# A hybrid decoder step on eight cores: token scales on a fourth of the columns per 32-row group, and an opening in fourths

## The diff under test

The sum of squares is written as four blocks of columns into four groups of 32 partitions, so root and reciprocal run on 128 partitions x 96 columns; four matmuls against a constant that picks one row of a group (`x_spread`) spread the result again over all partitions, into PSUM, and the scalings read it there. The modulation weights are loaded and multiplied in fourths of the model columns, in the same 8 loads of 1 MB, and a matmul against a selecting constant puts scale and shift of two k into 8 columns of one bank. The first six products have a bank each and run k by k between the fourths; matmuls of a constant on itself stand between (`keep_busy`). The loads of the first three projection weights are issued earlier, the third weight is split ahead of the loop, the second piece's square, sum and root stand later in the order of jobs, and its eight rows are scaled at jobs 8 and 9 (before: two rows each at jobs 6 to 9). Low parts of the row units come one job later.

```diff
-ADA_BUFS, ADA_ROWS, KH = 4, 2, KT // 2
+ADA_BUFS, ADA_ROWS, KH = 4, 4, KT // 2
+QUARTERS, KQ = 4, KT // 4
+PAIRED = 2 * PTILES
...
+        RS0 = PIECE // 4
+        MOD0 = RS0 + PIECE
+        scales = lambda p: bank(7 if p else 4)[:, RS0:RS0 + PIECE]
         f32 = lambda ap: ap.bitcast(F32)
+        product_out = lambda n: bank(n if n < PAIRED else n % 3)[:, 0:2 * E]
+        turned_out = lambda i: bank((6, 7, 6, 3, 6, 3)[i] if i < PAIRED else 5 + i % 2)[:, 0:2 * E]
+        turned_at = lambda n: (6, 6, 7, 8, 8, 9)[n] if n < PAIRED else n + TURN
...
+        small_at = {n + 1: [SMALLS.index(u) for u in splits_at[n] if u in SMALLS] for n in splits_at}
+        lows_at = {}
+        for n in sorted(splits_at):
+            for u in splits_at[n]:
+                lows_at.setdefault(n + (u in SMALLS), []).append(u)
...
-        THIRD_AT = 2
-        SQUARE_AT = (1, 9, 18)
-        SUM_AT = (4, 11, 22)
+        SQUARE_AT = (2, 9, 18)
+        SUM_AT = (7, 11, 22)
         ROOT_AT = tuple(n + 1 for n in SUM_AT)
-        PARTS_AT = {at + 1 + i: (p + 1, (2 * i, 2 * i + 1)) for p, at in enumerate(ROOT_AT) for i in range(KT // 2)}
-        GATE_LOAD = {3: range(GATE_BUFS), 7: range(GATE_BUFS, 2 * GATE_BUFS), 11: range(2 * GATE_BUFS, KT)}
-        GATE_RUN = {6: range(GATE_BUFS), 10: range(GATE_BUFS, 2 * GATE_BUFS), 14: range(2 * GATE_BUFS, KT)}
+        PARTS_AT = {8: (1, range(0, 4)), 9: (1, range(4, KT))}
+        PARTS_AT.update({at + 1 + i: (p + 2, (2 * i, 2 * i + 1)) for p, at in enumerate(ROOT_AT[1:]) for i in range(KT // 2)})
+        GATE_LOAD = {3: range(GATE_BUFS), 9: range(GATE_BUFS, 2 * GATE_BUFS), 12: range(2 * GATE_BUFS, KT)}
+        GATE_RUN = {9: range(GATE_BUFS), 12: range(GATE_BUFS, 2 * GATE_BUFS), 14: range(2 * GATE_BUFS, KT)}
...
+        ada_out = lambda quarter: bank(6)[:, quarter % 2 * 2 * P:(quarter % 2 + 1) * 2 * P]
...
+                load(0)
+                sp.dma_start(const[:, :], t["const"]).then_inc(const_in, 16)
+                sp.dma_start(vec[:, :], t["vec"]).then_inc(vec_in, 16)
                 for k in range(ADA_BUFS):
                     load_ada(k)
-                sp.dma_start(const[:, :], t["const"]).then_inc(const_in, 16)
-                sp.dma_start(vec[:, :], t["vec"]).then_inc(vec_in, 16)
-                load(0)
+                load(1)
                 for k in range(ADA_BUFS, 2 * ADA_BUFS):
                     load_ada(k)
-                load(1)
+                load(2)
                 sp.dma_start(gains[:, :, :].rearrange("p g e -> p (g e)"), t["k_gain"]).then_inc(gains_in, 16)
                 sp.dma_start(gain_rows[:, :], t["gain_rows"]).then_inc(gains_in, 16)
                 load_x(1)
-                load(2)
                 load_x(2)
                 load_x(3)
...
-                    nc.scalar.activation(rsx[:, 0:n], bank(7)[:, 0:n], ACT.Sqrt, bias=roots[:, 0:1], scale=1.0 / D).then_inc(x_ms, 1)
+                    nc.scalar.activation(rsx[:, 0:n // 4], bank(7)[:, 0:n // 4], ACT.Sqrt, bias=roots[:, 0:1], scale=1.0 / D).then_inc(x_ms, 1)
...
-                def first_highs(half):
-                    act.wait_ge(x_normed, half + 1)
-                    act.wait_ge(mod_ready, 2 * half + 2)
-                    for k in range(half * KH, (half + 1) * KH):
-                        nc.scalar.activation(hi_piece(0, k), x_piece(0, k), ACT.Identity, bias=addT[:, k, 0:1], scale=mulT[:, k, 0:1]).then_inc(h_hi, 1)
+                def first_highs(quarter):
+                    for k in range(quarter * KQ, (quarter + 1) * KQ):
+                        act.wait_ge(h_scaled, k + 1)
+                        nc.scalar.activation(hi_piece(0, k), x_piece(0, k), ACT.Copy).then_inc(h_hi, 1)
...
+                weights_hi(0)
                 x_root(0)
                 first_highs(0)
-                weights_hi(0)
                 first_highs(1)
                 weights_hi(1)
+                first_highs(2)
+                first_highs(3)
+                weights_hi(2)
...
-                        weights_hi(2)
...
-                            act.wait_ge(k_rs, i - 2)
+                            act.wait_ge(kst_ready, i - 2)
...
-                    nc.vector.reciprocal(rsx[:, 0:n], rsx[:, 0:n]).then_inc(x_rs, 1)
+                    nc.vector.reciprocal(rsx[:, 0:n // 4], rsx[:, 0:n // 4]).then_inc(x_rs, 1)
 
                 def h_parts(p, ks):
 
                     if ks[0] == 0:
-                        dve.wait_ge(x_rs, p + 1)
-                        dve.wait_ge(mod_ready, 4)
+                        dve.wait_ge(x_spread_done, p + 1)
+                        dve.wait_ge(mod_ready, 2 * QUARTERS)
...
-                        nc.vector.scalar_tensor_tensor(rows_k, rows_k, mulT[:, k, 0:1], prompt(rsx[:, 0:n].unsqueeze(1), p), ALU.mult, ALU.mult).then_inc(h_scaled, 1)
+                        nc.vector.scalar_tensor_tensor(rows_k, rows_k, mulT[:, k, 0:1], prompt(scales(p)[:, 0:n].unsqueeze(1), p), ALU.mult, ALU.mult).then_inc(h_scaled, 1)
...
-                    nc.vector.tensor_tensor(x_raw[:, ks, 0:PIECE], x_raw[:, ks, 0:PIECE], like_piece(rsx[:, 0:PIECE], 0, KH), ALU.mult).then_inc(x_normed, 1)
-
-                def first_parts(half):
-
-                    ks = range(half * KH, (half + 1) * KH)
-
-                    def lows(k):
-                        dve.wait_ge(h_scaled, k + 1)
-                        nc.vector.tensor_tensor(lo_piece(0, k), x_piece(0, k), f32(hi_piece(0, k)), ALU.subtract).then_inc(h_lo, 1)
-                    dve.wait_ge(mod_ready, 2 * half + 2)
+                    nc.vector.tensor_tensor(x_raw[:, ks, 0:PIECE], x_raw[:, ks, 0:PIECE], like_piece(scales(0), 0, KH), ALU.mult).then_inc(x_normed, 1)
+
+                def first_parts(quarter):
+
+                    ks = range(quarter * KQ, (quarter + 1) * KQ)
+
+                    dve.wait_ge(mod_ready, 2 * quarter + 2)
+                    dve.wait_ge(x_normed, quarter // 2 + 1)
+                    for k in ks:
+                        nc.vector.tensor_scalar(x_piece(0, k), x_piece(0, k), mulT[:, k, 0:1], addT[:, k, 0:1], ALU.mult, ALU.add).then_inc(h_scaled, 1)
                     for k in ks:
                         dve.wait_ge(h_hi, k + 1)
-                        nc.vector.tensor_scalar(x_piece(0, k), x_piece(0, k), mulT[:, k, 0:1], addT[:, k, 0:1], ALU.mult, ALU.add).then_inc(h_scaled, 1)
-                        if k > ks[0]:
-                            lows(k - 1)
-                    lows(ks[-1])
+                        nc.vector.tensor_tensor(lo_piece(0, k), x_piece(0, k), f32(hi_piece(0, k)), ALU.subtract).then_inc(h_lo, 1)
...
-                def modulation_rows(half):
-
-                    dve.wait_ge(ada_used, (half + 1) * ADA_BUFS)
-                    if half:
-                        dve.wait_ge(mod_T, 1)
-                    nc.vector.tensor_copy(mod_rows[:, :], bank(3 + half)[:, 0:2 * P]).then_inc(mod_rows_ready, 1)
-
-                def modulation(half):
-
-                    dve.wait_ge(mod_T, half + 1)
-                    dve.wait_ge(vec_in, 16)
-                    at = bank(5 + half)[:, 0:2 * P].rearrange("p (f j c) -> p j f c", j=4, c=QUAD)[:, :, :, 0:2]
-                    k0 = half * KH
-                    two = lambda ap: ap[:, k0:k0 + KH, :].rearrange("p (j f) c -> p j f c", f=2)
-                    each = lambda at_k: vec[:, at_k + k0:at_k + k0 + KH].rearrange("p (j f) -> p j f", f=2).unsqueeze(3).to_broadcast([P, 2, 2, 2])
-                    nc.vector.tensor_tensor(two(addT), at[:, 0:2], each(0), ALU.add).then_inc(mod_ready, 1)
-                    chained(nc.vector.tensor_tensor(two(mulT), at[:, 2:4], each(KT), ALU.add))
-                    mul = mulT[:, k0:k0 + KH, :]
-                    chained(nc.vector.tensor_scalar(mul, mul, 1.0, None, ALU.add))
-                    nc.vector.tensor_tensor(mul, mul, vec[:, 24 + k0:24 + k0 + KH].unsqueeze(2).to_broadcast([P, KH, 2]), ALU.mult).then_inc(mod_ready, 1)
+                def modulation_rows(quarter):
+
+                    dve.wait_ge(ada_used, 2 * (quarter + 1))
+                    if quarter:
+                        dve.wait_ge(mod_T, quarter)
+                    nc.vector.tensor_copy(mod_rows[:, :], ada_out(quarter)).then_inc(mod_rows_ready, 1)
+
+                def modulation(quarter):
+
+                    dve.wait_ge(mod_T, quarter + 1)
+                    at = bank(7)[:, MOD0 + 8 * quarter:MOD0 + 8 * (quarter + 1)].rearrange("p (f j c) -> p j f c", f=KQ, c=2)
+                    ks = slice(quarter * KQ, (quarter + 1) * KQ)
+                    each = lambda at_k: vec[:, at_k + quarter * KQ:at_k + (quarter + 1) * KQ].unsqueeze(2).to_broadcast([P, KQ, 2])
+                    nc.vector.tensor_tensor(addT[:, ks, :], at[:, 0], each(0), ALU.add).then_inc(mod_ready, 1)
+                    chained(nc.vector.tensor_tensor(mulT[:, ks, :], at[:, 1], each(KT), ALU.add))
+                    nc.vector.tensor_tensor(mulT[:, ks, :], mulT[:, ks, :], each(24), ALU.mult).then_inc(mod_ready, 1)
...
```

(159 more changed lines are left out.)

10 lines of the change are left out of this document (3 added, 7 removed).

## The program it belongs to

```python
def rms_norm(x, gain):
    xf = x.astype(jnp.float32)
    return xf * lax.rsqrt(jnp.mean(xf * xf, axis=-1, keepdims=True) + EPS) * gain.astype(jnp.float32)

def mixer_inputs(x, c, norm_g, w_ada, b_ada, w_in, q_gain, k_gain):
    B, L, _ = x.shape
    shift, scale, gate = jnp.split(jax.nn.silu(c) @ w_ada + b_ada, 3, axis=-1)
    h = (rms_norm(x, norm_g) * (1.0 + scale[:, None].astype(jnp.float32))
         + shift[:, None].astype(jnp.float32)).astype(x.dtype)
    proj = h @ w_in
    ...
    q = rms_norm(q.reshape(heads), q_gain[:, None, :]) * (HEAD_DIM ** -0.5)
    k = rms_norm(k.reshape(heads), k_gain[:, None, :])
```

## Where the time went without the edit

| what | value |
|---|---|
| median of 3 runs | 490.89 us |
| profiled execution, its own time | 493.54 us |
| profiled execution, span of the slowest core (core 2) | 491.7 us |
| spans of the eight cores | 481.3 to 491.7 us |
| mean granted TensorE clock of the cores | 0.972 to 0.982 |
| TensorE busy | 447.6 us, 91% of the span |
| VectorE busy | 295.5 us, 60% |
| ScalarE busy | 217.6 us, 44% |
| moved by DMA | 84.96 MB, mean 173 GB/s |
| chain that ended last | TensorE 72%, DMA 22% |

### Profiler output for the unedited kernel

How to read it: one execution, slowest core, us unless ns; L and a number is a source line. 1 busy time by engine, 2 the same in 40 slices (tenths; PEclk the granted TensorE clock), 3 DMA queues, 4 the chain that set the end, 5 groups by cost and what they waited for, 6 DMA issues and landing times.

```text
span 491.7 us, 9299 instructions; the slowest of 8 cores (481.3 to 491.7 us)
## 1 busy us (share of the span) xinstructions
PE 447.6 (91%) x3797; PEld 411.3 (84%) x3797; DVE 295.5 (60%) x558; ACT 217.6 (44%) x437; POOL 36.8 (7%) x71
## 2 busy tenths in 40 slices
PE   0647889999999988999998999989999999999997
PEld 0215879999989978888998999989888888899997
DVE  0482785874561388957885455346656565868842
ACT  1332736454462164444533543274754434663430
POOL 0000000019019700000000000000000000000000
PEclk9955989999999999999999999989999999999999
DMA  7999924213659765564574783945443352247541
GB/s 186 314 337 321 312 98 128 87 30 121 186 169 165 164 195 160 172 193 155 181 210 163 233 283 98 299 165 159 143 129 91 133 186 87 93 139 259 191 136 43
DMA packets 28793, 84.96 MB, mean 173 GB/s; under 512 B 3328, under 2 KB 13368, under 8 KB 26976
## 3 DMA queue, kind: packets, MB, share of 16 engines
q1 hardware_dynamic: 23568, 79.66, 53.5%
q10 hardware_dynamic: 5184, 4.72, 2.8%
HBM read 78.52 MB, written 16.87 MB: 194 GB/s over the span
## 4 chain that ended last, share of the span: by engine, by line
PE 72%; DMA 22%; DVE 2%; ACT 2%; SPq 1%; issue 1%; DVEq 0%
PE ps L1280 20%; PE ps L1282 19%; PE ps L1281 18%; DMA w_raw<-in_ws 15%; DMA ada_in<-in_ada 7%; PE ps L1487 3%; PE ps L1335 2%; PE ps L1469 1%; PE ps L1449 1%; PE ps L1396 1%; PE ps L1313 1%; PE ps L1451 1%; DVE wL L924 1%; PE ps L1408 1%; PE ps L1298 1%
## 5 line engine op out<-in xcount | busy, mean ns | idle before, releaser
L924 DVE TENSOR_TENSOR wL<-w_raw,wH 128x1024 fp32r<-128x1024 f32 (+1 forms) x68 | 95.3, 1406 | 40.1 <-ACT wH L688 40.1
L688 ACT ACTIVATE wH<-w_raw 128x1024 fp32r<-128x1024 f32 (+1 forms) x68 | 81.4, 1202 | 16.7 <-DMA w_raw<-in_ws 16.6
L1280 PE MATMUL ps<-wH,hH 128*128 128x256 f32 x288 | 84.7, 294 | 3.3 <-DVE kst L972 3.2
L1280 PE MATMUL ps<-clsH,wH 128*128 128x258 f32 x288 | 85.5, 297 | 0.0
L1282 PE MATMUL ps<-wL,hH 128*128 128x256 f32 x288 | 82.5, 286 | 0.0
L1282 PE MATMUL ps<-clsL,wH 128*128 128x258 f32 x288 | 82.4, 286 | 0.0
L1281 PE MATMUL ps<-wH,hL 128*128 128x256 f32 x288 | 82.3, 286 | 0.0
L1281 PE MATMUL ps<-clsH,wL 128*128 128x258 f32 x288 | 82.2, 286 | 0.0
L1280 PE MATMUL ps<-wH,clsH 128*128 128x256 f32 x224 | 64.5, 288 | 0.0
L1281 PE MATMUL ps<-wH,clsL 128*128 128x256 f32 x224 | 62.9, 281 | 0.0
L1282 PE MATMUL ps<-wL,clsH 128*128 128x256 f32 x224 | 62.7, 280 | 0.0
(11 more groups left out here) (227 smaller groups left out, 788.6 us busy)
## 6 DMA issues: line engine op xcount, KB each, us to landing
w_raw<-in_ws SPq DMA_DIRECT2D x56, 512.0 KB, 3.9
w_raw<-in_ws SPq DMA_DIRECT2D x12, 1024.0 KB, 7.1
ada_in<-in_ada SPq DMA_DIRECT2D x8, 1024.0 KB, 15.6
out_skv<-in_state SPq DMA_DIRECT2D x22, 340.0 KB, 5.1
x_raw<-in_xc SPq DMA_DIRECT2D x3, 1536.0 KB, 17.7
V<-in_gada SPq DMA_DIRECT2D x8, 512.0 KB, 6.1
out_kv<-kst ACTq DMA_DIRECT2D x22, 128.0 KB, 4.2
out_skv<-in_state SPq DMA_DIRECT2D x8, 344.0 KB, 5.0
```

The costliest lines, as they stand in the source:

```text
L688: nc.scalar.activation(slot_of(wH, n), slot_of(w_raw, n), ACT.Copy).then_inc(w_hi, 1)
L924: nc.vector.tensor_tensor(slot_of(wL, n), slot_of(w_raw, n), f32(slot_of(wH, n)), ALU.subtract).then_inc(w_lo, 1)
L1280: nc.tensor.matmul(out, sH, mvH, start=(i == 0), stop=False)
```

## Timing with the edit

New time over old: 1.0208, so slower.

The changed kernel takes 500.13 us (median; 499.73 to 502.13), the kernel before 490.9; the ratio is 1.0208, with a 95% interval of 1.0142 to 1.0274. It is slower by about 10 us, where 5 us less were forecast. The spans of the eight cores in the profiled executions go from a mean of 486.2 to one of 495.1 us, so the loss is not that of one core.

The account below looks back on a forecast made before the run. Up to 41.6 us the modulation weights' loads were taken to bound the kernel. Of 16 us gained at the six products, 5 were to remain behind the tenth product's gate: 490.9 - 5 = 486 us, range 477 to 491.

Parts of the forecast that it names:

- The end of the loads: In the opening: the last modulation load lands at 44 us, with one more projection weight (3.2 us) ahead of it.
- The six products should end near 53 us: In the opening: most of the first six products are done by the last landing; they end near 53 us, before 69.
- The second piece at the tenth product: TensorE waits for VectorE's 16 passes (9.2 us); tenth product ends near 76 us, gate near 77.5, before 82.6.
- The fall of the clock: The tenth product's wait drops the granted clock, slowing products behind it; 491 us in all; slower by over 2% 0.05.
- the way to the other side: Strongest way to a slower kernel: lower granted clock behind the tenth product's wait, plus 3 us of late modulation: 491 us.
- the late modulation: In the case of the lower granted clock, modulation coming late adds 3 us more.
- Behind it the order and TensorE's work are the old ones: Behind the tenth product and its gate nothing changes, so the 5 us saved there are carried to the end.

## Review

### Why the prediction was wrong

The prediction gave 486 us, 5 us less than before, because it saw two things: an opening that would finish the first six products near 53 us, and a second piece of tokens whose preparation would then hold up the tenth product until 76 us. The second was seen rightly and the first wasn't, and one step behind them was left out. The kernel took 500 us.

**The end of the loads: right.** The last modulation load was to land at 44 us. It did: it was issued at 33.0 us and took 11.1 us.

```profile
L428 SPq DMA_DIRECT2D ada_in<-in_ada x1: 327/327/327, 33.0 to 33.0; - x1
...
DMA to landing us min/median/max: 11.1/11.1/11.1
```

**"The six products should end near 53 us": the step that failed.** They ended at 62.3 us. The prediction took most of the six products as done when the last load landed, and the landing as the start of the last rows. Neither held. At 44.1 us 54 of their 144 matmuls had begun; the 90 left take 10.7 us at 0.119 us each, and the last two multiplies of loads with the turning of their results some 3 us more, where the forecast left 9 us for everything. And TensorE does its matmuls in the order of the program: the last load landed at 44.1 us and was multiplied at 51.46 us, 7.4 us later, behind 45 matmuls of products and the multiply of another load, though no wait for a load shows in this stretch. The Trainium skill says the same in "TensorE: Matmul & The Clock Gate", section "Step-by-step: what each phase is for": only weight loads are pulled ahead, and the matmuls stay in program order. The trace agrees with it in these 7.4 us. Then came two terms that the prediction had no row for: 2.27 us in which TensorE waited for the low parts of the last two rows, and matmuls at 0.21 instead of 0.12 us for some 3 us behind this wait, 1.6 us lost (36 matmuls took 5.9 instead of 4.3 us). With the loads multiplied as they landed, eight constant matmuls fewer, and nothing else changed, this wait and the slow matmuls were gone, and the kernel took 493.4 instead of 500.1 us; the six products then ended at 57.3 instead of 61.9 us in the mean of the cores, still not near 53.

**The second piece at the tenth product: right in kind, and the main cause.** The prediction said that the sum behind the eighth product and the scalings behind the ninth would make TensorE wait there, which by its sum puts the scalings on VectorE at about 66 to 75 us. They ran from 74.07 to 83.57 us, as long as estimated (9.5 against 9.2 us) and 8 us late. That lateness came with the six products: the square of this piece stood on ScalarE behind their key squares, and so began at 62.92 us though the piece had landed at 52.5. The tenth product took 8.3 us instead of 2.9. Before, this work lay under products seven to ten and cost TensorE nothing. With only this piece's square, sums, root, spread and scalings moved ahead, and the first products as late as in the change, the kernel took 491.8 us, 8.3 us less than the change, and of TensorE's waits at the tenth product one of 0.44 us was left. That is the main cause of the measured loss: what the opening gained was spent, with more, on a preparation that had been free.

The two don't add. With both mended the kernel took 489.3 us and not 485: the opening's order was worth 6.7 us alone and 2.5 us beside the earlier second piece, which itself was worth 8.3 us alone and 4.1 beside the new order. So how the loss is shared between them depends on which is mended first. The second piece lands only at 52.5 us (in the change its load was issued at 35.2 us and took 17.3 us), and with both edits its square begins as soon as it is there; its chain of square, sums, root, spread and 16 passes, in the places given to it, then sets the end of the tenth product. Whether an earlier load or other places would bring the rest was not tried.

**The fall of the clock: named as the way to the other side, and it came.** The granted clock was 0.80 from 75 to 100 us, a mean over both of its levels, where it was 1.00 before. The 24 gate multiplies took 2.79 instead of 1.50 us. The prediction allowed 5 us for this in an unlikely case, 3 of them for the late modulation; the gate alone lost 1.3. The Trainium skill, "TensorE: Matmul & The Clock Gate", section "What's actually happening", puts it so that the low level is the default and activity releases it; the trace agrees, as the low level follows the tenth product's row-by-row waits and goes some 4 us into the full products and multiplies behind them.

**"Behind it the order and TensorE's work are the old ones": wrong.** With the scales spread by TensorE, the reciprocal's result goes to TensorE and back where it stayed on VectorE before. At the fourth piece (the history rows) TensorE reached the spread while VectorE had a weight's low part of 2.29 us and a key norm ahead of the reciprocal: it waited 3.3 us, and the next product ran slowly, 4.5 us from its first matmul to its end where 2.9 us is usual. With this spread one product later the kernel took 497.1 instead of 500.1 us, though in another group of measurements than the change, and the mean span of the cores fell by 4.2 us.

The sum: 10.2 us late at the eleventh product (87.7 instead of the forecast 77.5 us; the six products alone were 9.3 late), and 3.3 + 1.6 us at the fourth piece, are 15.1 us; from the forecast 486 us to the measured 500.1 are 14. That they come so close is partly luck. In the mean of the cores the change is 7.3 us behind the kernel before at the last gate multiply (behind the 15th product), 11.4 us at the 25th product (138.7 against 127.3 us) and 8.9 us at the end, so 2.5 us come back behind it. In the same part, from 100 us on, TensorE's waits for loads fall from 5.0 us before to 0.9 us in the change (mean of the cores). Whether this is what gives the 2.5 us back was not tried.

### What to carry to other kernels

When loads land early, look at where their first use stands in the engine's program, and count the work that the engine still has ahead of it: here a landed load was multiplied 7.4 us later without any wait for it in the profile. When a stage is made earlier, move what the next stage needs by as much; work that was hidden under the old waits is on the path once they are gone. A small step that is handed to a third engine (here a spread by matmul) adds that engine's place in its own order as a wait, so put it where the other engine's result is already there.

### What the runs showed of the hardware

VectorE's reciprocal is priced by the columns: 2.54 us for 384, 0.74 us for 96, 0.54 us for 64, some 6.3 ns for each further column (1.80 us over 288), where a scaling pass over 384 columns takes 0.57 us (two in 1.14 us). That pass cost the same with its scales in PSUM as in SBUF (606 against 610 ns, the median of 16 records).

Matmuls without any use kept the granted clock at 1.00 from 15 to 43.5 us, where it was 0.82 without them. They cost 25.3 us of TensorE's busy time; without them the seventh product began 2.8 us later in the mean of the cores (64.7 instead of 61.9 us), and the kernel took 502.0 instead of 500.1 us, which lies within the intervals.
